# The order of VectorE's taps and gate operations in a causal depthwise convolution with a gate

### Which function is being tuned?

```python
def conv_ffn(h, w_up, w_conv, b_conv, w_down):
    a = h @ w_up                       # 1024 -> 5632
    C = a.shape[-1]
    a = lax.conv_general_dilated(      # causal, depthwise, width 3
        a, w_conv[:, None, :].astype(a.dtype), window_strides=(1,),
        padding=[(CONV_W - 1, 0)], dimension_numbers=('NWC', 'WIO', 'NWC'),
        feature_group_count=C) + b_conv.astype(a.dtype)
    g, val = jnp.split(a, 2, axis=-1)
    return (jax.nn.silu(g) * val) @ w_down

x = x + conv_ffn(rms_norm(x, norm_ffn_g[l]), w_up[l], w_conv[l], b_conv[l], w_down[l])
```

### Which lines change?

In all segments but the last, for each pair but a segment's first, gate_silu of the pair ahead moves from in front of the taps to between the two tap0, and gate_value from between tap2 and tap1 to behind the last tap0. No operation is added or taken away. The last segment keeps its order.

```diff
@@ -1306,16 +1306,16 @@
                             tap0(u, x)
                             tap0(u + 1, NCH + x)
                             return
-                        if x:
-                            gate_silu(j - 1)
                         tap2(c - 1)
                         tap2(c)
-                        if x:
-                            gate_value(j - 1)
                         tap1(u, x)
                         tap1(u + 1, NCH + x)
                         tap0(u, x)
+                        if x:
+                            gate_silu(j - 1)
                         tap0(u + 1, NCH + x)
+                        if x:
+                            gate_value(j - 1)
                 elif kind == "DN":
```

### What did one profiled run look like?

One profiled execution on the slowest core, in us unless ns is written; L12 is line 12 of the kernel. 1 busy time (PEld: TensorE's weight loads), 2 busy tenths in 40 slices (PEclk: granted clock), 3 DMA queues, 4 the chain that ended last, 5 costly groups with the idle time before them and its releaser, 6 DMA issues.

```text
span 2568.9 us, 67347 instructions; the slowest of 8 cores (2558.0 to 2568.9 us)
## 1 busy us (share of the span) xinstructions
PE 2305.9 (90%) x21518; PEld 1124.4 (44%) x21518; DVE 1851.0 (72%) x3418; ACT 1809.5 (70%) x2428; POOL 666.7 (26%) x674
## 2 busy tenths in 40 slices
PE   5899999986789898989999989999999989998997
PEld 2444444444344444444444444444444444444443
DVE  5777777753469837983898389749954994599686
ACT  4476666524678777877787778778877887887462
POOL 1000000001122223432343234325422542343141
PEclk9999999977899999999999999999999999999998
DMA  9889998667234324432443244315432633253231
GB/s 270 255 217 271 274 268 283 208 211 259 86 108 149 100 85 136 153 116 68 135 159 115 65 143 159 123 49 187 126 114 57 198 122 94 77 185 106 83 99 66
DMA packets 233843, 383.94 MB, mean 149 GB/s; under 512 B 18704, under 2 KB 181008, under 8 KB 230304
## 3 DMA queue, kind: packets, MB, share of 16 engines
q1 hardware_dynamic: 233216, 379.04, 48.0%
q10 hardware_dynamic: 288, 0.59, 0.1%
HBM read 318.09 MB, written 61.47 MB: 148 GB/s over the span
## 4 chain that ended last, share of the span: by engine, by line
PE 45%; issue 21%; DVE 21%; ACT 6%; DMA 3%; SPq 2%; DVEq 1%; POOL 0%; ACTq 0%; POOLq 0%; PEldq 0%
PE PS L1728 11%; PE PS L1718 8%; PE PS L1632 7%; PE PS L1609 6%; DVE Y L1260 4%; DVE Y L1255 4%; PE PS L1676 4%; PE PS L1451 4%; ACT PT L906 3%; PE PS L1456 3%; DVE VP L1166 1%; DVE Y L1246 1%; DVE Y L1227 1%; ACT AG L877 1%; DMA WST<-w_down 1%
## 5 line engine op out<-in xcount | busy, mean ns | idle before, releaser
L906 ACT ACTIVATE PT<-PS 128x1024 bf16<-128x1024 f32 (+3 forms) x1152 | 1076.8, 988 | 249.5 <-PE PS L1609 213.1
L1718 PE MATMUL PS<-HT,WR 128*128 128x512 bf16 x2816 | 731.7, 384 | 28.8 <-ACT AG L877 17.6
L1386 POOL TENSOR_TENSOR VP<-VR,WG 128x520 bf16<-128x520 bf16 x288 | 406.0, 1410 | 1240.1 <-PE PS L1632 693.9
L1632 PEld LDWEIGHTS PS<-VP,PT 128*128 128x128 bf16 x8832 | 382.9, 98 | 345.3 <-issue 216.0
L1632 PE MATMUL PS<-VP,PT 128*128 128x65 bf16 x8832 | 468.5, 195 | 16.8 <-DVE OB L1184 15.8
L1609 PE MATMUL PS<-QR,KR 64*128 64x512 bf16 (+2 forms) x2304 | 370.2, 379 | 75.6 <-ACT PT L906 73.8
L1401 POOL COPY AG<-AHALO 128x2 f32<-128x2 f32 x352 | 218.8, 630 | 499.6 <-DVE Y L1260 245.1
L1718 PEld LDWEIGHTS PS<-HT,WR 128*128 128x128 bf16 x2816 | 233.0, 98 | 217.9 <-issue 47.2
L1166 DVE TENSOR_TENSOR VP<-VR,WG 128x520 bf16<-128x520 bf16 x288 | 208.6, 726 | 148.5 <-PE PS L1632 139.5
L1728 PE MATMUL PS<-WD,ACTT 128*128 128x512 bf16 x1232 | 312.3, 378 | 0.0
L1260 DVE SCALAR_TENSOR_TENSOR Y<-AG,WC,Y 128x512 f32<-128x512 f32 x332 | 265.7, 840 | 0.0
(11 more groups left out here) (202 smaller groups left out, 2060.7 us busy)
## 6 DMA issues: line engine op xcount, KB each, us to landing
WR<-wusc SPq DMA_DIRECT2D x176, 512.0 KB, 3.6
VR<-vsc SPq DMA_DIRECT2D x288, 130.0 KB, 3.2
KR<-ksc SPq DMA_DIRECT2D x288, 128.0 KB, 3.2
XA<-x SPq DMA_DIRECT2D x15, 2048.0 KB, 14.0
WST<-w_up SPq DMA_DIRECT2D x44, 512.0 KB, 9.3
WR<-wosc SPq DMA_DIRECT2D x16, 1024.0 KB, 4.9
X<-x SPq DMA_DIRECT2D x8, 2048.0 KB, 10.1
out<-X SPq DMA_DIRECT2D x32, 512.0 KB, 5.0
```

Of the source, the lines that this page charges most:

```text
L906: a.activation(out=PT[s % NPT][:, :, d * 128:512], in_=sc[:, :, d * 128:512], func=AF.Exp).then_inc(s_exp, 1)
L1386: p.tensor_tensor(out=VP[1][n % NPR][:, :].rearrange("p (b c) -> p b c", b=8), in0=VR[n % NVR][:, :].rearrange("p (b c) -> p b c", b=8), i ...
L1632: r = pe.matmul(PSUM[:, o:o + 65], lhsT=PT[s % NPT][:, e, q * 128:(q + 1) * 128], rhs=VP[q // 2][n % NPR][:, (kb % 4) * VW + 65 * e:(kb % ...
L1718: r = pe.matmul(b, lhsT=WR[:, q % 4, k * 256 + y * 128:k * 256 + (y + 1) * 128], rhs=HT[:, k, :], start=(k == 0), stop=(k == 7))
```

### What were the times without the change?

| what | us |
|---|---|
| median of 3 timed runs | 2711.57 |
| lowest and highest of them | 2573.19, 2752.03 |
| the profiled execution's own time | 2570.44 |
| its span, slowest core (all: 2558.0 to 2568.9) | 2568.9 |
| TensorE matmul busy | 2305.9 (90%) |
| VectorE busy | 1851.0 (72%) |
| ScalarE busy | 1809.5 (70%) |
| GpSimd busy | 666.7 (26%) |

### What did the forecast say?

The prediction took TensorE to set the pace: of 40 us less tanh wait on ScalarE it would see about 20 us. The median of 2711.57 us less 20 us gave 2690 us, range 2535 to 2740.

### What happened to the run time?

Faster: a run takes 1.2% less time than it did.

| what | before | after |
|---|---|---|
| median of the timed runs, us | 2642.51 (4 runs) | 2544.92 (4 runs) |
| lowest of them | 2573.19 | 2539.66 |
| ratio of undisturbed runs | | 0.9878, 95% interval 0.9857 to 0.9898 |
| profiled execution's own time | 2570.44 | 2541.23 |
| its span, slowest core | 2568.9 | 2539.7 |

The changed kernel is 1.2% faster, some 31 us. Both medians hold disturbed runs, in which the cores of one die or of both are granted a lower clock and take longer; the ratio leaves them out, so it and not the two medians is the size of the effect.

What follows compares the result with a forecast made beforehand.

Steps and rivals of the forecast that it cites:

- TensorE sets the pace between 600 and 2330 us.: Claimed TensorE bounds this stretch, 278.55 us busy of the 300 us behind 1500 us.
- The tanh starts 0.69 us earlier, since gate_value no longer stands ahead of its tap.: ScalarE's tanh, waiting 78.6 us in 74 places for its tap: 51 us at most to gain, 40 us taken.
- VectorE's wait of 55.3 us nearly vanishes, and what is left turns into waits for the copies.: VectorE's wait for the tanh at the pair's head: two tap2 and two tap1 now cover it; no gain priced.
- TensorE sees about 20 us, under 1%.: Score matmuls waiting 71.6 us for exponentials: about half of the tanh's 40 us reaches TensorE.
- 2690 us.: Forecast time of the whole kernel: median of 2711.57 us less 20 us, range 2535 to 2740.
- The rival, tap1 finding the halo copy unfinished: Half a microsecond in each of 147 pairs, 74 us of VectorE, 30 for TensorE: 2740 us; no separate chance.

### Why was the prediction wrong?

The main cause of the measured 1.2% is VectorE's own standing time. In the kernel before, VectorE began each pair with gate_silu of the pair ahead and stood still for its tanh, 55.3 us in 40 waits, while a copy for its taps was often there already. With the change this wait is zero and 14.8 us of it come back as waits for copies, so VectorE wins 40.5 us; the kernel won about 31. Part of the difference went into VectorE's own operations: in the seven stretches of the span in which up tiles are worked off it was idle 39.6 us less, but busy 12.7 us longer. With gate_silu and gate_value one tap apart but both still ahead of the tap that the next tanh needs, the kernel took 0.9891 of the time before; with the order of the change, but gate_value swapped in front of the last tap, 1.0006. The first shows that the gain needs no gate out of the tanh's way, the second that it is lost when VectorE loses time in another place: gate_value then stood behind gate_silu, whose result it reads, and waited for it, 25.8 us in 145 waits.

- **"TensorE sets the pace between 600 and 2330 us."** This was the step that failed. It was read from a mean, 278.55 us busy of 300. In the up stretches (from the copy of a segment's first up tile to that of its 44th), some 60% of a segment, VectorE is the busiest engine: 136.88 of 143.90 us in segment 4. There 4.6 us less idle time of VectorE made the stretch 3.3 us shorter. TensorE's matmuls are busy 92% there (131.94 us), and yet the same work of theirs fitted into the 3.3 us less (131.15 of 140.60 us). So TensorE had gaps left that depend on VectorE; the way, by the tanh and the exponentials behind it on ScalarE, is read from the code and from waits, and no run isolates it. The Trainium skill, Perfetto Trace Analysis, section Optimization Strategy, says that a kernel can have several regimes with different most-contended engines; this trace agrees, with VectorE at 95% in the up stretch of segment 4 and at 46% in the rest behind it (47.81 of 103.40 us).
- **"The tanh starts 0.69 us earlier, since gate_value no longer stands ahead of its tap."** Here the gain was to come from, and little of it did. In the kernel with both gates still ahead of that tap ScalarE's wait fell too, from 78.6 to 61.1 us, and the time fell by 1.1%. With gate_value alone moved the tanh's way was as short as in the change, and the kernel took 0.9948 of the time before, less than half of the gain.
- **"VectorE's wait of 55.3 us nearly vanishes, and what is left turns into waits for the copies."** Right: 0 us, and 6.0 to 20.8 us. But the prediction gave it no price, since it took TensorE for the engine that sets the pace. This was the term to price.
- **"TensorE sees about 20 us, under 1%."** The score matmuls' wait for exponentials fell by 18.2 us, yet the time fell by 31. The term itself came out, but the sum had only this one wait in it. The idle time ahead of the score matmuls' weight loads, for which the profile shows no releaser, fell from 316.0 to 296.0 us as well.
- **"2690 us."** It was the median of 2711.57 us less 20, and that median was the middle one of three runs that spread from 2573 to 2752 us. From the lowest, 2573.19, the same sum would have said 2553; the changed kernel's lowest run took 2539.66. So the direction was right and the effect two thirds of the measured one, but the figure was off by the choice of what to subtract from. That the range of 2535 to 2740 us holds the measured 2544.92 says little, since it was made wide enough for the whole spread.
- **The rival, tap1 finding the halo copy unfinished**, didn't come: tap1 shows no idle time in either kernel (0.0 us at L1255).

The changed kernel keeps gate_silu and gate_value apart by one tap. That this matters about as much as the tanh wait was not seen before the runs: four orders that remove the tanh wait but put the gates side by side gained nothing.

### What carries over to other kernels?

Split a span into its stretches before naming the engine that bounds it: one that is 72% busy in the mean can be 95% busy where the change acts, and there much of what it stands still is time of the kernel (here 40.5 us of its waits against 31 us). On an engine that runs its operations in order, put the work whose inputs are surely there in front of the operation that waits for another engine. And keep a dependent operation one place away from the one whose result it reads: here one independent tap between them hid the wait.

### What did the runs show of the hardware?

In these traces a VectorE operation that doesn't read the result of the one just ahead, a gate_silu of 128x512 that lasts 0.68 us, starts 0.60 us after it; gate_value, which waits on a semaphore for that gate_silu, starts 0.85 us after it. When the 0.25 us fell in each pair, by a swap of gate_value and a tap, the kernel took 1.3% longer. The Trainium skill, VectorE: DVE Perf Modes, section The DRAIN you can't avoid, tells of a chain of copies in which a semaphore behind each costs nothing extra. That agrees with the 0.60 us, since every one of these operations updates a semaphore; what cost 0.25 us here was to wait for the operation just ahead.

Some VectorE operations that mostly last 0.54 to 0.74 us last 0.3 to 0.9 us longer. In the seven up stretches of the kernel before there were 131 such operations, and each overlapped in time with one of GpSimd's (L1386); another 167 overlapped with one and weren't longer. In the changed kernel there were 138, and 153 with gate_value swapped in front of the last tap, each again beside L1386. In the changed kernel the tap0 of 1.54 us at 1785.50 us stands beside this one on GpSimd:

```profile
1785.16 1.32 POOL L1386 TENSOR_TENSOR VP<-VR,WG 128x520 bf16<-128x520 bf16 x1 [2.59 <-PE PS L1632]
```

Which VectorE operation is hit changes with the order (more often tap0 in the change, gate_value where it stands right behind gate_silu). The Trainium skill, SBUF — State Buffer, section SBUF: two separate sides, describes a port pair that the two engines share and that one holds for a whole instruction; the stretched operations fit it, but no run here was made to isolate it.
